# A routed diffusion step, two layers on one core: the second norm's rows handled in three token parts, two of eight feature tiles by VectorE

## The diff under test

The multiply, the scale and shift, the turn and the store of the second norm go by three token parts: columns 0 to 255, 256 to 511 and 512 to 639. VectorE multiplies feature tiles 0 and 1 over all tokens, ahead of its top-token search; GpSimd multiplies tiles 2 to 4 and 5 to 7 in one instruction each for each part (six instead of eight instructions), with `row` broadcast over the tiles. ScalarE scales and shifts a part in eight instructions (24 in place of 16), and copies the first two turned token tiles out before it begins on the third part. TensorE waits for the part that its token tile lies in. What VectorE does with `GS_FIRST` stands unchanged at L1269 to L1271.

```diff
--- before.py
+++ after.py
@@ -100,7 +100,9 @@
 CONV_FIRST = 10
 LAST_BANKS = (0, 2, 6)
 NTURN = 5
-GS_FIRST = 0
+GS_FIRST = 2
+PARTS = ((0, 2 * P), (2 * P, LAT), (LAT, TOK))
+GROUPS2 = ((2, 5), (5, 8))
 CONV_MERGE = (5, 12, 12, 12, 16, 17)
 TURNS = ((1, 0), (2, 0), (2, 2), (3, 0), (3, 2))
 
@@ -512,8 +514,10 @@
                 for t in range(TT):
                     pool.dma_start(moe_rows[t * P:(t + 1) * P, :], zeros[:]).then_inc(s["zeroed"], 16)
                 pool.wait_ge(s["row_out"], seen("row_out"))
-                for k in range(GS_FIRST, KT):
-                    nc.gpsimd.tensor_tensor(mm_[:, k], x[:, k], row[:], ALU.mult).then_inc(s["tnorm_g"], 1)
+                for a, b in PARTS:
+                    for k0, k1 in GROUPS2:
+                        nc.gpsimd.tensor_tensor(mm_[:, k0:k1, a:b], x[:, k0:k1, a:b], row[:, a:b].unsqueeze(1).to_broadcast([P, k1 - k0, b - a]),
+                                                ALU.mult).then_inc(s["tnorm_g"], 1)
                 pool.wait_ge(s["small_free"], seen("small_free"))
                 if l < DEPTH - 1:
                     pool.dma_start(sm[:], small[l + 1]).then_inc(s["small_in"], 16)
@@ -825,13 +829,34 @@
                 nc.scalar.activation(aff[:], aff[:], ACT.Exp).then_inc(s["rt_b"], 1)
                 act.wait_ge(s["r_spread"], 2 * l + 2)
                 nc.scalar.copy(row[:], flat[:, 0:TOK]).then_inc(s["row_out"], 1)
-                for k in range(KT):
-                    modulate(k, 24, "tnorm" if k < GS_FIRST else "tnorm_g")
-                seen("hnorm", KT)
-                for t in range(TT):
+
+                def modulate_part(n):
+
+                    a, b = PARTS[n]
+                    c = 1 if a < LAT else 0
+                    for k in range(KT):
+                        if n == 0 and k == 0:
+                            act.wait_ge(s["tnorm"], seen("tnorm", GS_FIRST))
+                        if k in (GROUPS2[0][0], GROUPS2[1][0]):
+                            act.wait_ge(s["tnorm_g"], seen("tnorm_g"))
+                        ins = nc.scalar.activation(mm_[:, k, a:b], mm_[:, k, a:b], ACT.Identity,
+                                                   scale=coef[:, k, c:c + 1], bias=mods_of[l][:, 24 + k, c:c + 1])
+                    ins.then_inc(s["hnorm"], 1)
+
+                def token_rows(t):
+
                     act.wait_ge(s["h2tok_ps"], seen("h2tok_ps"))
                     b = 5 * (t % 2)
                     nc.scalar.copy(t_all[:, t], flat[:, b * 512:b * 512 + D]).then_inc(s["h2tok"], 1)
+
+                modulate_part(0)
+                modulate_part(1)
+                token_rows(0)
+                token_rows(1)
+                modulate_part(2)
+                seen("hnorm", 3)
+                for t in range(2, TT):
+                    token_rows(t)
                 if l < DEPTH - 1:
                     ada_out(l + 1, (4, 2, 3, 7))
 
@@ -1758,8 +1783,10 @@
                     ada_ahead((4, 2, 3, 7), (ada_in_a, ada_in_c), 0, 5)
                 pe.wait_ge(s["aff_in"], seen("aff_in"))
                 pe.wait_ge(s["row_out"], seen("row_out"))
-                pe.wait_ge(s["hnorm"], seen("hnorm", 2 * KT))
+                seen("hnorm", KT)
                 for t in range(TT):
+                    if t % 2 == 0:
+                        pe.wait_ge(s["hnorm"], seen("hnorm"))
                     if t >= 2:
                         pe.wait_ge(s["h2tok"], seen("h2tok"))
                     b = 5 * (t % 2)
```

## The computation

```python
def trunk_layer(x, cvec, lp, lam_init, ctx_kv):
    ...
    x = x + g1 * ((ga * y_a + gb * y_b + gc * y_c) @ lp['w_out'])
    h2 = rms_norm(x, lp['rms2_g']) * (1 + sc2) + sh2
    x = x + g2 * expert_choice_ffn(h2, lp['w_router'], lp['w1'], lp['w3'], lp['w2'])

def expert_choice_ffn(h, w_router, w1, w3, w2):
    B, L, D = h.shape
    cap = CAPACITY_FACTOR * L // N_EXPERTS          # 2 * L / 16
    aff = jax.nn.softmax(jnp.einsum('bld,de->ble', h, w_router).astype(jnp.float32), axis=-1)
    gate, idx = lax.top_k(jnp.swapaxes(aff, 1, 2), cap)
    xs = jax.vmap(lambda hb, ib: hb[ib])(h, idx)
    hid = jax.nn.silu(jnp.einsum('becd,edf->becf', xs, w1)) * jnp.einsum('becd,edf->becf', xs, w3)
    ye = jnp.einsum('becf,efd->becd', hid, w2) * gate[..., None].astype(h.dtype)
    ...
```

## Baseline

| | |
|---|---|
| time, median of three runs | 2931.35 us (2927.29 to 2937.1) |
| the profiled execution: time, span of its core | 2923.85 us, 2922.0 us |
| busy: PE, DVE, ACT, POOL | 94%, 67%, 53%, 12% |
| mean granted TensorE clock, full speed is 1 | 0.979 |
| GpSimd's multiply of one tile, 128x640 (L516), 16 of them | 1523 to 1545 ns |
| VectorE's subtraction of two SBUF tiles, 128x2048 (L1295) | mean 2284 ns |
| ScalarE's copy of 128x1024 from PSUM (L834), 10 of them | 1012 ns |
| the store of a token tile (L523), issue to landing | 2.9 to 7.3 us, median 4.9 |
| `row` ready to the first matmul of the first expert, layer 1 | 852.5 to 893.3 us |
| the same, layer 2 | 2293.6 to 2331.7 us |

### Profiler output for the unedited kernel

One profiled execution on the slowest core, in us unless ns is written; L12 is line 12 of the kernel. 1 busy time (PEld: TensorE's weight loads), 2 busy tenths in 40 slices (PEclk: granted clock), 3 DMA queues, 4 the chain that ended last, 5 costly groups with the idle time before them and its releaser, 6 DMA issues.

```text
span 2922.0 us, 42099 instructions
## 1 busy us (share of the span) xinstructions
PE 2746.4 (94%) x17280; PEld 2228.5 (76%) x17280; DVE 1947.2 (67%) x2011; ACT 1548.1 (53%) x1995; POOL 346.6 (12%) x239
## 2 busy tenths in 40 slices
PE   6999997999988999999989999989999599999998
PEld 5988886999975666666689888879999466666666
DVE  3266667773347888888843666677534588888886
ACT  5245555223236777777642455542232477777774
POOL 0411010000020011111113011100000201111110
PEclk9999999999998999999999999999999799999999
DMA  7223322223368999999932233222222599999996
GB/s 263 80 80 98 102 95 81 71 81 109 119 221 307 375 371 375 374 375 372 334 127 73 80 109 105 67 87 73 83 91 101 186 347 372 376 375 373 373 374 237
DMA packets 373999, 605.63 MB, mean 207 GB/s; under 512 B 13040, under 2 KB 164720, under 8 KB 373040
## 3 DMA queue, kind: packets, MB, share of 16 engines
q1 hardware_dynamic: 360496, 551.67, 53.6%
q0 software_dynamic: 13312, 51.28, 5.7%
HBM read 572.62 MB, written 30.28 MB: 206 GB/s over the span
## 4 chain that ended last, share of the span: by engine, by line
PE 68%; DMA 14%; DVE 7%; ACT 4%; issue 4%; SPq 1%; POOL 1%; DVEq 0%; ACTq 0%; POOLq 0%
PE ps L1375 19%; PE ps L1377 19%; PE ps L1376 19%; DMA m_raw<-in_w 12%; DVE m_lo L1295 4%; PE ps L1571 3%; PE ps L1604 2%; PE ps L1593 1%; PE ps L1420 1%; SPq L332 1%; ACT probs L552 1%; DVE stats L1071 1%; POOL m L516 1%; DMA raw<-in_w_in 1%; ACT o_tok L571 1%
## 5 line engine op out<-in xcount | busy, mean ns | idle before, releaser
L843 ACT CAST m_hi<-m_raw 128x2048 fp32r<-128x2048 f32 x384 | 732.9, 1912 | 293.7 <-DMA m_raw<-in_w 277.7
L1295 DVE TENSOR_TENSOR m_lo<-m_raw,m_hi 128x2048 fp32r<-128x2048 f32 x384 | 861.6, 2284 | 27.8 <-PE ps L1377 13.2
L1375 PE MATMUL ps<-h_hi,w_hi 128*128 128x384 f32 (+2 forms) x1408 | 440.2, 313 | 17.3 <-DVE h_lo L992 10.0
L1376 PE MATMUL ps<-h_lo,w_hi 128*128 128x384 f32 (+2 forms) x1408 | 437.2, 310 | 0.0
L1377 PE MATMUL ps<-h_hi,w_lo 128*128 128x384 f32 (+2 forms) x1408 | 437.1, 310 | 0.0
L1375 PE MATMUL ps<-m_hi,xs_hi 128*80 128x512 f32 x1024 | 405.7, 396 | 3.4 <-DVE xs_lo L1312 3.4
L1376 PE MATMUL ps<-m_lo,xs_hi 128*80 128x512 f32 x1024 | 403.4, 394 | 0.0
L1377 PE MATMUL ps<-m_hi,xs_lo 128*80 128x512 f32 x1024 | 402.4, 393 | 0.0
L1375 PEld LDWEIGHTS ps<-h_hi,w_hi 128*128 128x128 f32 x1408 | 268.1, 190 | 22.6 <-issue 22.5
L1375 PE MATMUL ps<-w_hi,h_hi 128*128 128x256 f32 x960 | 280.7, 292 | 4.0 <-ACT qk_a L698 2.0
L1377 PE MATMUL ps<-w_hi,h_lo 128*128 128x256 f32 x960 | 272.1, 283 | 0.0
(11 more groups left out here) (292 smaller groups left out, 4680.0 us busy)
## 6 DMA issues: line engine op xcount, KB each, us to landing
m_raw<-in_w SPq DMA_DIRECT2D x384, 1024.0 KB, 10.3
raw<-in_w_in SPq DMA_DIRECT2D x72, 512.0 KB, 5.0
raw<-in_w_ada SPq DMA_DIRECT2D x64, 512.0 KB, 4.9
raw<-in_w_gate SPq DMA_DIRECT2D x48, 512.0 KB, 4.6
ada_in_a<-in_w_ada SPq DMA_DIRECT2D x10, 1024.0 KB, 11.9
raw<-in_w_proj_a SPq DMA_DIRECT2D x16, 512.0 KB, 4.0
raw<-in_w_out SPq DMA_DIRECT2D x16, 512.0 KB, 6.3
x_kept<-x POOLq DMA_DIRECT2D x2, 2560.0 KB, 10.8
```

The lines of the kernel that those rows point to most:

```text
L843: nc.scalar.copy(m_hi[:, g % HIS], m_raw[:, g % RAWS]).then_inc(s["m_high"], 1)
L1295: nc.vector.tensor_tensor(m_lo[:, g % LOS], m_raw[:, g % RAWS], m_hi[:, g % HIS].bitcast(F32), ALU.subtract).then_inc(s["msplit"], 1)
L1375: pe.matmul(out, wh, xh, start=first, stop=False, skip_group_check=True)
L1376: pe.matmul(out, wh, xl, start=False, stop=False, skip_group_check=True)
```

## On the chip

Run time stayed within half a per cent, up by 0.17%.

The changed kernel took 2935.26 us (median of 20 runs, 2928.62 to 2940.68) beside 2929.77 us for the kernel before (median of 20, 2924.98 to 2937.1). The ratio is 1.0017, with a 95% interval of 1.0010 to 1.0023: about 5 us slower, where 5.3 us faster was forecast.

A forecast was written before the change was run, and what follows sets the result against it. The prediction took the second norm's chain up to the first gather as the bound in both layers. Gains of 3.1 us (second layer) and 2.2 us (first) summed to 5.3 us, giving 2926 us, range 2919 to 2933.

The forecast's parts named there:

- Step 1: Making the second norm's rows, both layers: TensorE multiplies nothing; layer 2's chain, GpSimd's 12.01 us through last store, delays gather.
- Step 2: Ahead of VectorE's search: its two tiles cost about 0.75 us each, mostly filling 1.40 us idle; lists slip 0.2 us.
- rival: Second norm's multiplies: GpSimd's broadcast instructions at half rate disturb VectorE's search; each layer loses about 4 us, 2940 us; chance 0.06.
- Step 3: Layer 2, end of the second norm: ScalarE becomes the limit; the last store leaves 3.6 us earlier, landing near 2316.3.
- Step 4: First layer: the last store leaves about 2.3 us earlier; DMA is saturated, so a gain of 2.2 us is counted.
- Step 5: Layer 2, first gather: the lists, at 2316.6, take over from the stores as the limit; the gather gains 3.1 us.

## Looking back

### Why the prediction was wrong

The prediction was 2926 us, 5.3 us faster, within 2919 to 2933; the measured time was 2935.26 us, and the forecast had the wrong sign. Times after `row` count from the end of ScalarE's copy of the inverse roots to `row`, on which the multiplies wait.

**The main cause.** VectorE's share of the multiplies made the expert lists 3 us late, so the gather began no earlier than before; and the first gather of the second layer then took 13.15 us in place of 8.13, because GpSimd's writing of its descriptors lasted 6.61 us in place of 2.37, until VectorE had done all three of its waiting weight subtractions. With three tiny memsets of VectorE ahead of the subtractions the descriptors took 2.24 us, and the first expert matmul came 5.3 us earlier (37.8 us after `row` in place of 43.0); the kernel took 2924.66 us. With the subtractions made to wait for the descriptors, these took 0.98 us, and the kernel took 2924.31 us; a part of that gain is that the weight loads, which follow the subtractions, then went out behind the gather, whose rows landed 2.9 us after the descriptors in place of 6.5. VectorE's share of the multiplies alone, without the three parts, gave the same 6.62 us and 2931.53 us; the three parts alone, without VectorE's share, gave 2.38 us and 2926.14 us.

**Step 1: what bounds the stretch.** Right for the second layer: GpSimd's eight multiplies, the turns and the stores led to the gather, and whatever shortened that stretch shortened the program. In the first layer TensorE was not idle meanwhile, as the forecast had it: it was busy 7.7 of 13 us with the next layer's modulation. Over all kernels tried the change of the two stretches in the profiles agrees with that of the measured time within some 1 us, but for one (a memset of GpSimd ahead of the gather), where the profile was 1.4 us shorter and the time about 2.6 us longer.

**Step 2: "VectorE's two tiles cost about 0.75 us each" and fill its idle time.** This step failed first. Alone a tile takes 0.82 us, so the size was fair; but beside GpSimd each took 2.44 us, and GpSimd's first ones grew too. GpSimd's own share, 6/8 of 12.01 us, is 9.0 and not 9.2 as forecast; from first to last its six instructions took 9.0 us alone and 10.2 beside VectorE. The search began 4.8 us after `row` and not 1.8, and the lists came at 25.9 us and not 22.9. With GpSimd held back until VectorE was done, the search began at 1.6 us and the lists came at 22.7 us. The Trainium skill, page "SBUF — State Buffer", section "SBUF: two separate sides", states this rule: a VectorE instruction with both inputs in SBUF and a GpSimd instruction that reads SBUF exclude each other for a whole instruction, and which one waits is a matter of which was issued first. The trace agrees: GpSimd's multiply began at 851.65, VectorE's at 851.68, and the latter's 2.44 us is close to 0.82 plus GpSimd's 1.80, though 0.18 short of it. The prediction named a disturbance only in its rival (GpSimd's broadcast instructions at half rate, disturbing VectorE's search, slower with a chance of 0.06), and in the wrong place: the broadcast cost nothing, and what suffered were the multiplies.

**Step 3: the last store leaves 3.6 us earlier in layer 2.** It left 0.7 us earlier: 21.65 us after `row` in place of 22.34. ScalarE could only begin when VectorE's tiles were there, at 4.94 us and not at about 1.8; its own 11.2 us (7.98 plus 3.18) were as estimated. The three parts with all tiles on GpSimd brought the gather forward by 2.6 us, near the 3.1 forecast; with VectorE going first and GpSimd after it, it was 3.1 us. So that term was near, and it was spent on the conflict.

**Step 4: the first layer gains 2.2 us.** It gained nothing by this. The DMA engines are busy with expert weights there (share 1.05), and the last store landed 28.3 to 28.6 us after `row` whether it was issued 22.0 us after it (subtractions held back), 21.3 (before), 19.9 (three parts alone) or 19.3 (VectorE first). An earlier issue only waited longer. In the changed kernel it was issued at 21.5, no earlier than before. The prediction saw the saturation (a share of 1.05) and took off 0.1 us for it where all of it was to be taken off.

**Step 5: once the stores are early, the lists bound the gather.** Right, but with lists 3 us late there was nothing left: the gather began 26.8 us after `row` in both kernels. Up to here the change would have been worth 0 us, not 5.

**The step that was not there.** That a gather's time depends on what VectorE does beside it was in no term. The kernel before showed it: its first gathers' descriptors took 2.3 and 2.4 us, while others of the same kernel took 0.91 to 0.92 us where no weight subtraction was running when they began. In the kernel before they got in after the first subtraction; in the changed one only after the third. The Trainium skill, page "SBUF — State Buffer", section "Who interferes with whom", tells of GpSimd being kept from writing descriptors by VectorE, for two-port instructions, and infers that VectorE's instructions on two tensors do not do so. In this case's runs such subtractions do hold the indirect gather, 0.98 us without them and 6.61 us with them, and the measurement decides.

**What stays open.** Why the descriptors got in after the first subtraction in some gathers and only after the last in others. The first gathers had them at 2.2 to 2.4 us where they began 0.78 to 0.90 us behind the first subtraction, and at 6.6 us both times that they began 0.93 us behind it. Three memsets of VectorE in between undid the long wait though the gather still waited last for the lists, and the program was faster by about 7 us (0.25% by the two ratios; the kernel before itself measured 2929.77 us beside the changed kernel and 2925.92 beside this one), so it is not the wait for the lists. Nor does the offset decide by itself. Two later gathers began 0.93 us behind a subtraction and took 2.15 us, and in the kernel before two that began 0.10 and 0.12 us behind one took 2.98 and 5.16 us. Over the eight profiles a weight subtraction ended during the descriptor writing of 188 of 256 gathers: 166 were done 0.8 to 0.9 us after the first such end, and 22 only after the second or third. In all 22 that was the last subtraction of a run without a pause; VectorE then stood idle for 1.1 us or more. So a gather that did not get in at the first end waited for the whole run, and what makes it miss the first is not known. Whether the kernel before would gain as much from holding its subtractions was not tried either.

### What to carry to other kernels

Before moving work of two SBUF operands to VectorE to relieve GpSimd, look at whether GpSimd is working on SBUF at that moment: here 1.6 us of VectorE work became 4.8 us, and running one after the other (ratio 0.9989) was better than side by side (1.0017). Look too at what VectorE runs while GpSimd writes the descriptors of a transfer that the program waits for; one wait of VectorE for the descriptors was worth about 11 us, in part because the bulk loads that VectorE's work sets free then went out behind the gather. And an earlier store is worth nothing while bulk loads keep the DMA engines full: read the landing, not the issue.

### What the runs showed of the hardware

- VectorE's 128x640 fp32 multiply of two SBUF tiles: 818 ns alone, 2176 ns beside GpSimd's 128x640 multiplies (1534 ns), 2440 ns beside its 128x768 ones (1801 ns).
- GpSimd's descriptors for a gather of 80 rows: 0.91 to 0.98 us with nothing in the way, 2.2 to 2.4 us when they got in after one of VectorE's 2.28 us subtractions, 6.6 us after three of them; of 188 gathers during which a subtraction ended, 166 were done 0.8 to 0.9 us after the first end, and 22 only when the run of subtractions was over.
- The same gather's rows landed 2.9 us after the descriptors with a DMA share of 0.42, and 5.8 and 6.5 us after them with weight loads beside them and shares of 0.90 and 1.01.
- An operand broadcast over four tiles cost GpSimd nothing: 2.34 us for 1024 columns, against 1.53 us for 640, which is 2.3 and 2.4 ns per column.
